# A hybrid decoder layer on eight cores: tokens stationary in the feed-forward part, weights streamed in records of 512 columns

## The chip, the cores and the metric

The kernel runs on the 8 cores of one Trainium2 chip. Each core computes a whole inference step of its own share: 128 prompt tokens and one sample token. The metric is the device time of the slowest core in microseconds (us).

## What is computed

One decoder layer has a mixer (an RWKV-7 recurrence and gated linear attention, both read from one input projection) and a feed-forward part. The change touches only what follows the mixer's merged output:

```python
h = h + mix.astype(h.dtype)                      # mix = merged @ w_o
xn = rmsnorm(h, params['norm_ffn'][l])
gate, up = split_cols(xn @ params['ffn_w_gu'][l], (FFN_HIDDEN, FFN_HIDDEN))
h = h + ((jax.nn.silu(gate) * up) @ params['ffn_w_down'][l]).astype(h.dtype)
...
y = rmsnorm(h, params['norm_final'])
```

The model width is 1024, the hidden width 2816, everything is float32. Per core the rows of `h` are 128 prompt tokens (1024 over 8 cores) and one of the 8 sample tokens.

## The kernel before

Every engine has its program written out by hand, and semaphores order them. In the part in question activations lie by channels: `H`, `X2`, `SQ` and `HID` have the channel on the partitions, in tiles of 128 channels, and 129 columns (`NO` = 128 prompt tokens and the sample token). `KT` = 8 tiles make the model width, `FT` = 22 the hidden width.

TensorE computes units. A unit (`unit`, `UNITS` = 8 + 44) is one output tile of 128 channels: 8 fp32 products, weights 128 x 128 stationary, 129 columns moving, accumulated in one of four PSUM banks (`NB`). Units 0 to 7 are the output projection from `MG`, the merged mixer output; then `mean_square(0)` adds up squares with a matrix of ones; units 8 to 51 are gate and up tiles in turn. Down is 8 output tiles of 22 products each in banks 5 and 6, then `mean_square(1)`. All these matmuls go through the helper at L579, all activations through L1069.

VectorE adds the residual to a unit (L1743, one instruction per unit, `H` = bank x 0.5 + `HX`), scales by the inverse root mean square and the gain (`X2`, L1747), multiplies silu(gate) by up (L1752), adds down to `H` (L1756) and normalises for the output (L1759). ScalarE computes the squares, the inverse root by logarithm and exponential, and silu. `unit` waits before unit u for the release of unit u - 4's bank; for the output projection that is the sum at L1743.

Weights stream from HBM. SP's queue has 16 slots `UR` of 512 KB, which lie over the mixer's input buffers, for `w_o` and `w_gu`, and four slots `DR` of 1408 KB, over the mixer's weight buffers, for `w_d`. After the last value projection of the mixer, at about 888 us, SP issues 16 transfers (L489): all of `w_o` and 8 of gate/up. Each further one waits for `unit_done`; the first four of `w_d` (L492) go out behind transfer 24, the others (L495) when their slot is read. At the end SP stores eight pieces of `yT` (L498). POOL waits for `merged`, the semaphore of the finished mixer, and then loads the residual input `HX` (L567). VectorE waits for it ahead of its first sum.

The order of the mixer before is by hand too: pairs of heads whose projections are put between the steps of the recurrence. The diff there only merges semaphores of weight loads that are never in use at the same time (`gw_loaded` and `pw` become `weights_loaded`, with counts that go on from 4).

Of the kernel before, what the change touches and what calls it, by code (L numbers as in the profile page):

```python
# [38 lines left out]
GH = 4  # L39
# [77 lines left out]
NU, ND, NB = 16, 4, 4  # L117
UNITS = KT + 2 * FT
# [46 lines left out]
def hybrid_step(nc, xT, xo, gains, consts, w_lo, w_glo, mu_lo, w_gla, w_gla2, glapar, w_pair, par,  # L165
                gla_s, wkv_s, w_o, w_gu, w_d, yT, shT, wkvp, glap, wkvs, glas):
    with ExitStack() as ctx:
# [145 lines left out]
        UR = [at(xh_at + D * j, D) for j in range(NU)]  # L313
        assert NU * D <= mg_at
        DR = [at(wb_at + F * j, F) for j in range(ND)]
        assert wb_at + ND * F <= par_at
# [3 lines left out]
        RS = at(take(NO), NO)  # L320

        slot_loaded = [sem(f"slot{j}_loaded") for j in range(NU)]
        x_loaded, u_loaded = slot_loaded[0:KT], slot_loaded
# [14 lines left out]
        gw_loaded = {part: sem(f"gla_weights_{part}_loaded") for part in ("A2", "B", "V", "K", "Q")}  # L338
# [14 lines left out]
        pw = {part: sem(f"pair_weights_{part}_loaded") for part in "LKRVG"}  # L353
# [27 lines left out]
        h_loaded = sem("h_loaded")  # L381
        d_loaded = [sem(f"down{j}_loaded") for j in range(ND)]
        unit_done, down_done = sem("unit_done"), sem("down_done")
# [3 lines left out]
        silu_ready, hid_ready = sem("silu_ready"), sem("hidden_ready")  # L387
        y_ready, yn_ready = sem("residual_ready"), sem("y_ready")
# [12 lines left out]
        def _(sp):  # L401
# [83 lines left out]
            for u in range(UNITS):  # L485
                if u >= NU:
                    sp.wait_ge(unit_done, u - NU + 1)
                src = w_o[u, :, :] if u < KT else w_gu[(u - KT) // 2, :, (u - KT) % 2 * D:((u - KT) % 2 + 1) * D]
                sp.dma_start(UR[u % NU], src).then_inc(u_loaded[u % NU], 16)  # L489
                if u == NU + KT:  # L490
                    for m in range(ND):
                        sp.dma_start(DR[m], w_d[m, :, :]).then_inc(d_loaded[m], 16)  # L492
            for m in range(ND, KT):
                sp.wait_ge(down_done, m - ND + 1)
                sp.dma_start(DR[m % ND], w_d[m, :, :]).then_inc(d_loaded[m % ND], 16)  # L495
            for kt in range(KT):
                sp.wait_ge(yn_ready, kt + 1)
                sp.dma_start(yT[kt, :, :], X2[:, kt, :]).then_inc(stored, 16)  # L498
# [78 lines left out]
        def _(pe):  # L577
# [451 lines left out]
            def unit(u, x):  # L1029
                pe.wait_ge(u_loaded[u % NU], 16 * (u // NU + 1 + (u % NU < KT)))  # L1030
                if u >= NB:
                    taken(u - NB)
# [831 lines left out]
```

## Time and profile before

| | us |
|---|---|
| three runs | 1102.77, 1129.05, 1099.33 (median 1102.77) |
| the profiled execution, as a run | 1102.76 |
| its span on the slowest core (core 3), first to last instruction | 1101.0 |
| spans of the eight cores | 1085.6 to 1101.0 |

A profile comes from one execution and shows the slowest core. Engines are PE (TensorE, matmuls), PEld (its weight loads, which may overlap matmuls), DVE (VectorE), ACT (ScalarE), POOL (GpSimd) and SP, whose queue issues DMAs. An fp32 matmul of the program appears as two LDWEIGHTS and two MATMUL instructions, a transpose as one of each. MATMUL ends are modelled, so starts are the safer reading. PEclk is the granted share of TensorE's clock (1.00 is 2.4 GHz, 0.50 is 1.2 GHz). A releaser is what ended an engine's idle time.

### The profile page before, as it was taken

Reading aid. Unit: us, or ns where it says so; the run is one execution under the profiler, and the core shown is the slowest. Engines: PE = TensorE matmul, PEld = TensorE weight load, DVE = VectorE, ACT = ScalarE, POOL = GpSimd, SP = SyncE. Lnnn points to the kernel's source line nnn. Section 1 sums busy time; section 2 is a strip of 40 time slices with the busy share of each in tenths; the row PEclk is TensorE's granted clock in tenths of the full one; section 3 lists DMA queues with packets and bytes.
Section 4 is the critical chain, followed back from the end, with each engine's and each line's share of the span. In section 5 each row is a group of like instructions: output and inputs, shape, how many; then the busy total and the mean of one; then the engine's idle time right before and its main releaser. Section 6 shows DMA issues by size and latency. Waiting matters only on the chain.

```text
span 1101.0 us, 27237 instructions; the slowest of 8 cores (1085.6 to 1101.0 us)
## 1 busy us (share of the span) xinstructions
PE 1000.1 (91%) x12400; PEld 888.7 (81%) x12400; DVE 471.9 (43%) x1043; ACT 321.6 (29%) x552; POOL 147.3 (13%) x86
## 2 busy tenths in 40 slices
PE   6799999998898999899899999999999947789997
PEld 3789989898798698598688688688787846689996
DVE  0933333433263564555554555565555542210001
ACT  4452423332541441441431441332323300110010
POOL 0300000001131211211311211320320210000000
PEclk9799999999899899899899799899899975699999
DMA  8310303111211111120121130130320163379641
GB/s 261 114 59 25 106 24 106 46 66 56 57 28 41 61 37 31 60 43 26 61 42 25 61 63 5 62 64 2 81 45 2 27 196 131 103 244 332 251 166 66
DMA packets 73620, 90.23 MB, mean 82 GB/s; under 512 B 54160, under 2 KB 56416, under 8 KB 71328
## 3 DMA queue, kind: packets, MB, share of 16 engines
q1 hardware_dynamic: 72416, 85.84, 25.9%
q0 software_dynamic: 1088, 2.64, 0.8%
q8 instruction: 98, 1.61, 0.6%
q14 instruction: 18, 0.15, 0.0%
HBM read 80.06 MB, written 8.40 MB: 80 GB/s over the span
## 4 chain that ended last, share of the span: by engine, by line
PE 80%; DVE 8%; issue 5%; ACT 3%; DMA 3%; SPq 1%; DVEq 0%; ACTq 0%
PE bank L579 78%; ACT phase L1069 1%; DMA phase<-in_w_glo 1%; PE bank L876 1%; DVE phase L1551 1%; DMA gram_relay<-phase 1%; DVE phase L1546 1%; DVE phase L1562 1%; DVE phase L1421 1%; DMA phase<-gram_relay 1%; ACT L1065 1%; PE bank L852 1%; SPq L410 1%; DVE phase L1712 1%; PE bank L840 0%
## 5 line engine op out<-in xcount | busy, mean ns | idle before, releaser
L579 PEld LDWEIGHTS bank<-phase 64*64 64x64 f32 (+2 forms) x4504 | 180.1, 144 | 89.6 <-issue 41.5
L579 PE MATMUL bank<-phase 64*64 64x64 f32 (+3 forms) x4504 | 223.5, 237 | 27.8 <-DVE phase L1562 17.1
L579 PE MATMUL bank<-phase,kept 64*64 64x64 f32 (+2 forms) x2368 | 212.0, 265 | 10.9 <-ACT phase L1069 7.9
L579 PEld LDWEIGHTS bank<-phase,kept 64*64 64x64 f32 (+1 forms) x2368 | 182.0, 168 | 26.4 <-issue 7.3
L579 PE MATMUL bank<-x_parts,wk_high 128*128 128x342 f32 x624 | 154.7, 331 | 14.6 <-DVE x_parts L1405 10.2
L579 PE MATMUL bank<-kept 128*128 128x129 f32 (+3 forms) x752 | 135.0, 319 | 17.7 <-ACT phase L1069 8.4
L579 PEld LDWEIGHTS bank<-kept 128*128 128x128 f32 (+1 forms) x752 | 101.8, 200 | 32.4 <-DVE kept L1672 8.2
L579 PEld LDWEIGHTS bank<-x_parts,wk_high 128*128 128x128 f32 x624 | 106.6, 191 | 19.4 <-issue 10.7
L1069 ACT ACTIVATE phase<-bank,kept 128x342 f32<-128x342 f32 (+2 forms) x120 | 62.0, 536 | 186.7 <-PE bank L579 182.3
L579 PE MATMUL bank<-kept,phase 64*64 64x64 f32 (+2 forms) x2072 | 93.8, 231 | 20.0 <-issue 19.5
L579 PE MATMUL bank<-x_parts,wv_high 128*128 128x342 f32 x384 | 106.5, 362 | 0.0
L579 PEld LDWEIGHTS bank<-kept,phase 64*64 64x64 f32 (+2 forms) x2072 | 86.3, 146 | 24.1 <-issue 22.4
L579 PE MATMUL bank<-wv_high,x_parts 128*128 128x256 f32 (+1 forms) x544 | 100.3, 284 | 1.6 <-ACT phase L1149 1.6
L579 PE MATMUL bank<-x_parts,wk_low 128*128 128x342 f32 x312 | 100.5, 322 | 0.0
L1069 ACT ACTIVATE phase<-phase 128x1025 f32<-128x1025 f32 (+4 forms) x93 | 76.8, 836 | 80.0 <-DVE phase L1756 37.7
L1069 ACT ACTIVATE phase<-bank 128x512 f32<-128x512 f32 (+1 forms) x102 | 45.3, 478 | 144.3 <-PE bank L579 94.4
L579 PEld LDWEIGHTS bank<-wv_high,x_parts 128*128 128x128 f32 (+1 forms) x544 | 80.9, 182 | 3.5 <-ACT phase L1149 2.0
L579 PE MATMUL bank<-wv_low,x_parts 128*128 128x256 f32 (+1 forms) x288 | 79.2, 280 | 0.0
L579 PEld LDWEIGHTS bank<-x_parts,wv_high 128*128 128x128 f32 x384 | 67.9, 203 | 5.7 <-issue 0.5
L1562 DVE SCALAR_TENSOR_TENSOR phase<-bank,phase 128x64 f32<-128x64 f32 x128 | 36.0, 282 | 78.0 <-PE bank L579 76.7
L579 PE MATMUL bank<-x_parts,wv_low 128*128 128x342 f32 x192 | 64.4, 335 | 0.0
L579 PEld LDWEIGHTS bank<-x_parts,wk_low 128*128 128x128 f32 x312 | 59.5, 191 | 0.0
(150 smaller groups left out, 959.6 us busy)
## 6 DMA issues: line engine op xcount, KB each, us to landing
kept<-in_w_gu SPq DMA_DIRECT2D x44, 512.0 KB, 18.7
kept<-in_w_pair SPq DMA_DIRECT2D x32, 512.0 KB, 4.8
kept<-in_w_d SPq DMA_DIRECT2D x8, 1408.0 KB, 9.4
kept<-in_w_gla SPq DMA_DIRECT2D x8, 1024.0 KB, 6.9
phase<-in_xT SPq DMA_DIRECT2D x8, 513.0 KB, 8.6
kept<-in_w_gla SPq DMA_DIRECT2D x8, 512.0 KB, 6.4
gram_relay<-phase SPq DMA_DIRECT2D x16, 256.0 KB, 3.9
kept<-in_w_o SPq DMA_DIRECT2D x8, 512.0 KB, 9.1
```

The costliest lines, as they stand in the source:

```text
L410: sp.dma_start(GPAR, glapar[:, :]).then_inc(par_loaded, 16)
L579: return nc.tensor.matmul(out, lhsT, rhs, start=start, stop=stop)
L852: last = nc.tensor.transpose(bank[QUERIES_BANK[hf]][:, c * CR:(c + 2) * CR], AR0[:, cc:cc + 2, :].rearrange("p c t -> p (c t)"), IDF)
L876: last = nc.tensor.transpose(bank[TOKENS_BANK[m]][:, c * P:(c + 1) * P], src[:, (4 * (m % 2) + c) * P:(4 * (m % 2) + c + 1) * P], IDF)
L1065: nc.scalar.add_instruction(mybir.InstLoadActFuncSet(name=nc.get_next_instruction_name(), act_func_set_id=which, ins=[], outs=[]))
L1069: return nc.scalar.activation(out, in_, func, bias=bias, scale=scale)
L1421: ins = V_.scalar_tensor_tensor(dst[:, c0:c0 + m], bank[b][:, 0:m], rest, t0[:, c0:c0 + m], ALU.mult, ALU.add)
L1546: V_.scalar_tensor_tensor(K, K, par1(P_KK), EM, ALU.mult, ALU.mult).then_inc(kk_ready, 1)
L1551: V_.tensor_tensor(AR0, K[:, 0:T].rearrange("p (c t) -> p c t", t=CR), EP[:, :, 0:CR], ALU.mult).then_inc(ar_ready, 1)
L1562: V_.scalar_tensor_tensor(SS[(c + 1) % 2], bank[3][:, 0:HD], DC[:, c:c + 1], NS[:, c, :], ALU.mult, ALU.add).then_inc(s_ready, 1)
L1712: last = V_.tensor_tensor(of_parity(NS, hf), src, each(decay, CR), ALU.mult)
```

## The change

In the feed-forward part the operands change sides. The normalised tokens `X2[:, kt, 0:128]` become the stationary operand, and the weights stream as moving operand, 512 columns (256 of gate, 256 of up) per product. A step j (`NJ` = 11) has 8 products into one bank and gives 256 hidden columns by tokens. ScalarE takes silu of the gate half, VectorE multiplies, and TensorE transposes the result back by two 128 x 128 transposes (`turned`), so that ScalarE can put it into `HID` as stationary operand of down. Down adds up 22 x 2 products of 512 columns in banks 6 and 7, into which eight products with the identity have put `H`, by tokens, while the second normalisation is computed.

The sample token is no longer a column of these products. VectorE multiplies each record of 512 weight columns by the token's value per channel (one scalar per partition) and accumulates in `ACC`, 8 records per step; TensorE adds up the 128 partitions by four products per step with one column of ones as moving operand. In down VectorE does the same with 20 records of 1024 columns (`ACD`); the last two come by 16 one-column products on TensorE, and 8 more add up `ACD`.

Weights now come in tiles of 1 MB through 14 slots: 8 over the mixer's inputs, issued as early as the old ones were, and 6 over its weight buffers, which wait for `merged`. A slot of gate/up or down is free when both TensorE (`tile_used`) and VectorE (`tile_summed`) have read it. POOL also loads the final gain as a row (`GROW`, 512 KB) behind `HX`. The output is normalised by tokens from the two PSUM banks and stored in two pieces of 256 KB and one small one. The host arranges weights and outputs to suit.

The diff without host arrangement, declarations and the merged semaphores:

```diff
@@ block.sync
-            for u in range(UNITS):
-                if u >= NU:
-                    sp.wait_ge(unit_done, u - NU + 1)
-                src = w_o[u, :, :] if u < KT else w_gu[...]
-                sp.dma_start(UR[u % NU], src).then_inc(u_loaded[u % NU], 16)
...
+            for n in range(TILES):
+                slot, old = n % TILE_SLOTS, n - TILE_SLOTS
+                if n == FROM_X:
+                    sp.wait_ge(merged, NP)
+                if old >= GU0:
+                    sp.wait_ge(tile_used, old - GU0 + 1)
+                    sp.wait_ge(tile_summed, old - GU0 + 1)
+                elif old >= 0:
+                    sp.wait_ge(out_done, 2 * old + 2)
+                sp.dma_start(WT[slot], w_o[n, :, :] if n < GU0 else w_gu[n - GU0, :, :] if n < DOWN0 else
+                             w_d[n - DOWN0, :, :]).then_inc(slot_loaded[slot], 16)
+            for hf in range(2):
+                sp.wait_ge(yn_ready, hf + 1)
+                sp.dma_start(yt[:, hf * 512:(hf + 1) * 512], YT[:, hf * 512:(hf + 1) * 512]).then_inc(stored, 16)
+            sp.wait_ge(yn_ready, 3)
+            sp.dma_start(ys[:, :], YS).then_inc(stored, 16)
@@ block.gpsimd
             pool.dma_start(HX, xo.rearrange("k p n -> p k n")).then_inc(h_loaded, 16)
+            pool.dma_start(GROW, gain_row[:, :]).then_inc(gain_loaded, 16)
@@ block.tensor
+            def gate_up(j):
+                if j >= 2:
+                    pe.wait_ge(hid_tok, j - 1)
+                for q in range(2):
+                    w = tile(GU0 + 2 * j + q)
+                    for k in range(4):
+                        kt = 4 * q + k
+                        last = mm(bank[j % 2][:, 0:512], X2[:, kt, 0:OWN], w[:, k * 512:(k + 1) * 512],
+                                  kt == 0, kt == KT - 1)
+                    last.then_inc(tile_used, 1)
+
+            def turned(j):
+                pe.wait_ge(hid_tok, j + 1)
+                if j >= 2:
+                    pe.wait_ge(hid_ready, j - 1)
+                for b in range(2):
+                    last = nc.tensor.transpose(bank[2 + j % 2][:, b * P:(b + 1) * P], HT[j % 2][:, b * P:(b + 1) * P], IDF)
+                last.then_inc(turned_done, 1)
+                pe.wait_ge(tile_summed, 2 * j + 2)
+                if j >= 2:
+                    pe.wait_ge(cols_hid, j - 1)
+                for b in range(4):
+                    last = mm(bank[4 + j % 2][:, b:b + 1], ACC[j % 2][:, b * P:(b + 1) * P], ONES[:, 0:1], True, True)
+                last.then_inc(cols_done, 1)
...
+            for kt in range(KT):
+                mm(bank[6 + kt // 4][:, kt % 4 * P:kt % 4 * P + P], H[:, kt, 0:OWN], IDF, kt % 4 == 0, False)
             pe.wait_ge(xn2_ready, KT)
-            for u in range(KT, UNITS):
-                unit(u, X2)
...
+            for j in range(NJ):
+                gate_up(j)
+                if j:
+                    turned(j - 1)
+            for ft in range(FT):
+                if ft == 4:
+                    turned(NJ - 1)
+                if ft % 2 == 0:
+                    pe.wait_ge(hid_ready, ft // 2 + 1)
+                    w = tile(DOWN0 + ft // 2)
+                if ft == FT - 1:
+                    pe.wait_ge(cols_hid, NJ)
+                    for g in range(2):
+                        for m in range(KT):
+                            mm(bank[5][:, m:m + 1], w[:, g * D + m * P:g * D + m * P + P],
+                               HID[:, SUMMED + g, OWN:NO], g == 0 and m == 0, False)
+                    pe.wait_ge(tile_summed, GU_TILES + DOWN_TILES - 1)
+                    for m in range(KT):
+                        last = mm(bank[5][:, m:m + 1], ACD[:, m * P:m * P + P], ONES[:, 0:1], False, m == KT - 1)
+                    last.then_inc(cols_done, 1)
+                for hf in range(2):
+                    c = ft % 2 * D + hf * 512
+                    last = mm(bank[6 + hf][:, 0:512], HID[:, ft, 0:OWN], w[:, c:c + 512], False, ft == FT - 1)
+                if ft % 2:
+                    last.then_inc(tile_used, 1)
@@ block.scalar
+            def hidden_out(j):
+                act.wait_ge(turned_done, j + 1)
+                nc.scalar.copy(HID[:, 2 * j:2 * j + 2, 0:OWN], bank[2 + j % 2][:, 0:2 * P]...)
+                act.wait_ge(cols_done, j + 1)
+                f(SCO[j % 2], bank[4 + j % 2][:, 0:2], ACT.Silu).then_inc(cols_silu, 1)
...
+                f(SIL[j % 2], bank[j % 2][:, 0:2 * P], ACT.Silu).then_inc(silu_ready, 1)
...
+            for hf in range(2):
+                nc.scalar.activation(YT[:, hf * 512:(hf + 1) * 512], bank[6 + hf][:, 0:512], ACT.Square, bias=0.0,
+                                     scale=1.0, accum_out=SS3[:, hf:hf + 1]).then_inc(yt_sq, 1)
@@ block.vector
+            def scaled(acc, w, x, first):
+                if first:
+                    return V_.tensor_scalar(acc, w, x, None, ALU.mult)
+                return V_.scalar_tensor_tensor(acc, w, x, acc, ALU.mult, ALU.add)
+
+            def sample_sums(j):
+                if j >= 2:
+                    dve.wait_ge(cols_done, j - 1)
+                for q in range(2):
+                    w = tile(GU0 + 2 * j + q)
+                    for k in range(4):
+                        kt = 4 * q + k
+                        last = scaled(ACC[j % 2], w[:, k * 512:(k + 1) * 512], X2[:, kt, OWN:NO], kt == 0)
+                        if k < 3:
+                            step(last)
+                    last.then_inc(tile_summed, 1)
+                    dve.wait_ge(tile_summed, 2 * j + q + 1)
+            for j in range(NJ):
+                sample_sums(j)
+                dve.wait_ge(silu_ready, j + 1)
+                if j >= 2:
+                    dve.wait_ge(turned_done, j - 1)
+                V_.tensor_tensor(HT[j % 2], bank[j % 2][:, 2 * P:4 * P], SIL[j % 2], ALU.mult).then_inc(hid_tok, 1)
+                if j:
+                    sample_hidden(j - 1)
+            for ft in range(SUMMED):
+                if ft == 4:
+                    sample_hidden(NJ - 1)
+                if ft % 2 == 0:
+                    dve.wait_ge(cols_hid, ft // 2 + 1)
+                    w = tile(DOWN0 + ft // 2)
+                last = scaled(ACD, w[:, ft % 2 * D:ft % 2 * D + D], HID[:, ft, OWN:NO], ft == 0)
...
+            for hf in range(2):
+                V_.scalar_tensor_tensor(YT[:, hf * 512:(hf + 1) * 512], bank[6 + hf][:, 0:512], SS2[:, 0:1],
+                                        GROW[:, hf * 512:(hf + 1) * 512], ALU.mult, ALU.mult).then_inc(yn_ready, 1)
```

## Rows read from the trace of the kernel before

**Rows 1.** The page: span, and engines with busy us, share and instructions.
```profile
span 1101.0 us, 27237 instructions; the slowest of 8 cores (1085.6 to 1101.0 us)
PE 1000.1 (91%) x12400; PEld 888.7 (81%) x12400; DVE 471.9 (43%) x1043; ACT 321.6 (29%) x552; POOL 147.3 (13%) x86
```

**Rows 2.** The chain that ended last, from 949 us: start, us, what.
```profile
949.49 18.60 PE bank L579 x144
...
971.11 121.66 PE bank L579 x1072
```

**Rows 3.** Windows: stretch, length, busy us (instructions) by engine, clock, DMA, GB/s.
```profile
968.20:971.10 2.90, 0.00 (x0) 0.00 (x0) 2.19 (x8) 1.88 (x3) 0.00 (x0) 1.00 0.58 223
971.10:975.00 3.90, 3.89 (x20) 3.89 (x21) 0.00 (x0) 0.16 (x1) 0.00 (x0) 0.56 0.00 0
975.00:1000.00 25.00, 25.00 (x227) 25.00 (x226) 2.05 (x7) 1.94 (x8) 0.00 (x0) 1.00 0.96 304
```

**Rows 4.** Timeline of the end: start, us, engine, line, operation, out<-in, count, idle.
```profile
1091.00 0.29 DVE L1756 TENSOR_TENSOR phase<-bank,phase 128x129 f32<-128x129 f32 x1 [4.62 <-PE bank L579]
...
1093.92 3.66 SPq L498 DMA_DIRECT2D out_yT<-phase  x8
```

**Rows 5.** Timeline of TensorE from 13.6 us, wide fp32 MATMULs at full clock.
```profile
13.22 10.23 PE L579 MATMUL bank<-phase,kept 128*128 128x342 f32 x35
```

**Rows 6.** Timeline from 118.9 us, one-column MATMULs between wide ones.
```profile
119.31 0.40 PE L579 MATMUL bank<-wv_high,x_parts 128*128 128x256 f32 x2
...
119.55 0.28 PE L579 MATMUL bank<-wv_low,x_parts 128*128 128x256 f32 x1
119.55 0.53 PEld L579 LDWEIGHTS bank<-phase 128*128 128x128 f32 x4
119.67 0.50 PE L579 MATMUL bank<-phase 128*128 128x1 f32 x4
...
120.03 0.48 PE L579 MATMUL bank<-wv_high,x_parts 128*128 128x256 f32 x2
```

**Rows 7.** Timeline of TensorE from 314.4 us: transposes (L840 and L852).
```profile
314.55 0.60 PE L840 MATMUL bank<-kept,phase 128*128 128x128 f32 x4
314.98 0.38 PE L852 MATMUL bank<-kept,phase 128*128 128x128 f32 x2
```

**Rows 8.** VectorE's groups, 626 to 632 us: busy us, mean ns, idle us.
```profile
L1546 DVE SCALAR_TENSOR_TENSOR phase<-phase,kept 128x1025 f32<-128x1025 f32 x1 | 1.3, 1279 | 0.0
```

**Rows 9.** VectorE's groups of the whole span.
```profile
L1747 DVE SCALAR_TENSOR_TENSOR phase<-phase,kept 128x129 f32<-128x129 f32 x8 | 2.2, 348 | 2.2 <-ACT phase L1069 2.2
L1491 DVE TENSOR_TENSOR phase<-bank,phase 128x256 f32<-128x256 f32 x32 | 13.6, 425 | 4.6 <-PE bank L579 1.8
L1517 DVE SCALAR_TENSOR_TENSOR kept<-bank,kept 128x1 f32<-128x1 f32 x8 | 1.7, 210 | 0.0
```

**Rows 10.** Timeline from 944 us: dependent VectorE instructions, residual input, first and fourth sum.
```profile
947.77 0.30 DVE L1591 TENSOR_TENSOR kept<-kept 128x129 f32<-128x129 f32 x1 [1.98 <-ACT kept L1069]
948.10 0.35 DVE L1592 TENSOR_SCALAR kept<-kept 128x129 f32<-128x129 f32 x1
...
949.73 0.92 POOL L567 DMA_DIRECT2D phase<-in_xo  x1 [5.22 <-DVE kept L1595]
...
955.34 0.56 DVE L1743 SCALAR_TENSOR_TENSOR phase<-bank,phase 128x129 f32<-128x129 f32 x2 [5.90 <-DMA phase<-in_xo]
...
959.18 0.29 DVE L1743 SCALAR_TENSOR_TENSOR phase<-bank,phase 128x129 f32<-128x129 f32 x1 [1.49 <-PE bank L579]
```

**Rows 11.** ScalarE's groups of the whole span, as in rows 9.
```profile
L1069 ACT ACTIVATE phase<-bank 128x512 f32<-128x512 f32 x64 | 34.7, 595 | 13.9 <-PE bank L852 8.2 <-PE bank L876 5.7
```

**Rows 12.** DMA issues, 110 to 116 us: count, size, us to landing.
```profile
kept<-in_w_gla SPq DMA_DIRECT2D x2, 1024.0 KB, 6.8
out_glap<-phase POOLq DMA_DIRECT2D x1, 128.0 KB, 5.7
```

**Rows 13.** DMA issues, 264 to 276 us.
```profile
out_glap<-phase POOLq DMA_DIRECT2D x1, 128.0 KB, 2.0
```

More of the change, by code:

```diff
@@ L310, in hybrid_step @@
         TG = at(take(NO), NO)
[L313 to L316, printed above, removed]
+        WT = [at(xh_at + TW * j, TW) for j in range(FROM_X)]
+        WT += [at(wb_at + TW * j, TW) for j in range(TILE_SLOTS - FROM_X)]
+        assert FROM_X * TW <= mg_at and wb_at + (TILE_SLOTS - FROM_X) * TW <= par_at
         o = PHASE
@@ L320, in hybrid_step @@
         RS = at(take(NO), NO)
-        slot_loaded = [sem(f"slot{j}_loaded") for j in range(NU)]
-        x_loaded, u_loaded = slot_loaded[0:KT], slot_loaded
+        ACC = [at(take(512), 512) for _ in range(2)]
+        ACD = at(take(D), D)
+        SIL, HT = [at(take(2 * P), 2 * P) for _ in range(2)], [at(take(2 * P), 2 * P) for _ in range(2)]
+        SCO = [at(take(2), 2) for _ in range(2)]
+        GROW, YT = at(take(D), D), at(take(D), D)
+        YS, SQS, SS3, SS2 = at(take(KT), KT), at(take(KT), KT), at(take(3), 3), at(take(2), 2)
+        slot_loaded = [sem(f"slot{j}_loaded") for j in range(TILE_SLOTS)]
+        x_loaded = slot_loaded[0:KT]
         ones_loaded, con_loaded, par_loaded = sem("ones_loaded"), sem("con_loaded"), sem("par_loaded")
@@ L379, in hybrid_step @@
         smp_new, smp_out = sem("sample_state_ready"), sem("sample_out_done")
-        h_loaded = sem("h_loaded")
-        d_loaded = [sem(f"down{j}_loaded") for j in range(ND)]
-        unit_done, down_done = sem("unit_done"), sem("down_done")
+        h_loaded, gain_loaded = sem("h_loaded"), sem("gain_row_loaded")
+        out_done, tile_used, tile_summed = sem("out_unit_done"), sem("tile_used"), sem("tile_summed")
         h_ready, sq2, ms_done, ms_ln = sem("h_ready"), sem("squares_ready"), sem("mean_square_done"), sem("ms_log_ready")
@@ L502, in _ @@
             sp.wait_ge(sw_stored, 16)
[L503 removed]
+            sp.wait_ge(stored, 16 * 3)
         @block.gpsimd
@@ new lines, in _ @@
+            pe.wait_ge(merged, NP)
+            for m in range(KT):
+                out_unit(m)
+            for kt in range(KT):
+                pe.wait_ge(sq2, kt + 1)
+                last = mm(bank[4][:, 0:NO], ONES, SQ[:, kt, :], kt == 0, kt == KT - 1)
+            last.then_inc(ms_done, 1)
+            pe.wait_ge(h_ready, KT)
+            for kt in range(KT):
+                mm(bank[6 + kt // 4][:, kt % 4 * P:kt % 4 * P + P], H[:, kt, 0:OWN], IDF, kt % 4 == 0, False)
+            pe.wait_ge(xn2_ready, KT)
@@ L1748, in _ @@
                                         ).then_inc(xn2_ready, 1)
[L1749 to L1756 removed]
+            dve.wait_ge(xn2_ready, KT)
@@ new lines, in _ @@
+            for ft in range(SUMMED):
[5 more added lines that the diff above has]
+                last = scaled(ACD, w[:, ft % 2 * D:ft % 2 * D + D], HID[:, ft, OWN:NO], ft == 0)
+                if ft % 2 == 0:
+                    step(last)
+                else:
+                    last.then_inc(tile_summed, 1)
+                    dve.wait_ge(tile_summed, GU_TILES + ft // 2 + 1)
@@ L1854 @@
     r = [{k: np.asarray(one["out_" + k]) for k in outs} for one in res]
-    y = np.stack([one["yT"].reshape(D, NO).T for one in r])
+    y = np.stack([np.concatenate([one["yt"], one["ys"].T.reshape(1, D)], 0) for one in r])
     sh = np.stack([one["shT"].transpose(2, 1, 0).reshape(2, D) for one in r])
```

171 lines of the change are left out of this document (85 added, 86 removed).

## The prediction

> **What bounds the kernel now.** I read the page first: the span is 1101.0 us, and TensorE is busy for 91% of it [rows 1]. The execution took 1102.76 us as a run, so 1.76 us lie around the span; the median of the runs shown is 1102.77 us, so a sum made against this execution needs no correction. Then I read the chain of waits from 949 us on, since the diff touches nothing ahead of `merged`. It is TensorE almost without a break: 18.60 us for the output projection and first mean square, 3 us on ScalarE and VectorE, and one piece of 121.66 us that holds all of gate/up, down and the last mean square [rows 2]. Third came the stages one by one: DMA share and rate, busy engines and clock [rows 3]. VectorE works 2.05 of 25 us there and the DMA engines are nearly full, but TensorE has no gap, so it waits for no weight. The stretch is therefore priced by what TensorE executes, and everything else counts only if it gets later than TensorE.
>
> **What TensorE loses.** From 971.11 us to the sum that follows the last down product at 1091.00 us [rows 2, 4] are 119.9 us for 528 products (2 x 22 x 8 gate/up, 8 x 22 down). Each is fp32 and runs as two MATMULs; each of these streams 129 columns. In the steady stretch 227 of them fill 25 us, 0.11 us each [rows 3]. The first 3.9 us are at half the granted clock (1.2 instead of 2.4 GHz) after 3.0 us in which TensorE did nothing [rows 3]; 20 MATMULs there instead of 35 cost about 1.7 us.
>
> **What TensorE gets.** (a) 88 + 44 products of 512 columns. The nearest row is fp32 with 342 columns: 35 MATMULs in 10.23 us, the last lasting 0.45 of it, so 9.78/34 = 0.288 us each, 0.84 ns per column [rows 5]. 512 columns give 0.431 us, 0.86 us per product, 113.7 us in all. Before, (119.9 - 1.7)/528 is 0.224 us per product, 118.2 us; that is a gain of only 4.5 us, because a MATMUL of 129 columns already takes 0.87 ns per column: its weight load is hidden.
> (b) The sample token leaves the moving operand, where it was one column of 129, and returns as products whose moving operand is one column: 4 per step of 256 hidden columns (44), and 16 + 8 at the end of down, 68 in all, 136 MATMULs, each with its own 128 x 128 weight load. The trace has such a run: four one-column MATMULs, four weight loads in 0.53 us, and 0.48 us from one wide MATMUL's start to the next (119.55 to 120.03) where 0.12 is usual (119.31 to 119.55 for two) [rows 6]. So each costs between 0.09 (0.36/4) and 0.112 us (a MATMUL of 129 columns above, whose load it includes). I take 0.112, since here the runs are 8 and 48 long and their loads have nothing to hide behind: 136 x 0.112 = 15.2 us.
> (c) 22 transposes of 128 x 128 in one MATMUL each: four take 0.43 us [rows 7], so 22 x 0.109 = 2.4 us.
> (d) H is put into the two result banks by 8 identity products, 16 x 0.112 = 1.8 us. They stand in the 3.0 us in which TensorE waited for X2 [rows 2], so they cost nothing; if X2 came at once they would cost their 1.8 us. They shorten the silence ahead of the half-clock stretch from 3.0 to 1.2 us. Whether the clock still falls no row says: the bounds are 0 and 1.7 us lost as before; I take 0, as the value of the stretches that no silence precedes [rows 3].
> The sum is 113.7 + 15.2 + 2.4 = 131.3 us against 119.9: 11.4 us more.
>
> **VectorE, newly loaded.** Per step it multiplies and accumulates 8 records of 512 columns by one scalar per partition. Rows: 348 ns for 129 columns, 1279 ns for 1025 [rows 8, 9], 1.04 ns per column, so 0.746 us for 512, and 0.035 us until the next instruction that waits for it can start (947.77, 0.30 long, to 948.10) [rows 10]. 8 x 0.78 = 6.25; hidden product of 256 from PSUM 0.425 [rows 9]; a small product 0.21 [rows 9]; together 6.95 us with their gaps. TensorE needs 16 x 0.431 + 2 x 0.109 + 8 x 0.112 = 8.0 us per step. VectorE is hidden with 1 us to spare, and a lag is harmless for a step, because TensorE turns step j-1 after the products of step j. In down it sums 20 records of 1024, 20 x 1.31 = 26 us, beside 21 x 1.72 = 36 us on TensorE. ScalarE has three short instructions per step, each under the 0.6 us of 512 columns [rows 11].
> The Trainium skill (Vector Engine (DVE) Microarchitecture Reference, Points that are easy to get wrong) says that scalar-tensor-tensor with two SBUF sources that are not bf16 runs at half throughput. Here 1025 fp32 columns from two SBUF tiles took 1279 ns, under 1.25 ns each, so no run here shows it; its time is the second rival.
>
> **Weights.** A step consumes two tiles of 1.05 MB in 8.0 us, 262 GB/s, and down one in 3.44 us, 305 GB/s; the trace shows 304 GB/s over 25 us [rows 3]. Six tiles are issued at `merged`, four more during the output projection; with the four loaded early some ten stand ready when gate/up begins, and up to 14 later. I cost it at nothing; the 29 tiles issued from 949.5 us on would have to come at under some 205 GB/s to be late (30.4 MB in 148 us).
>
> **The residual input.** This is the step that is moved past something: SP now waits at its ninth tile for `merged` and then issues six tiles at once, just when POOL, waiting for the same, issues HX. Before, HX had the DMA engines to itself: issued at 949.73, used at 955.34. TensorE must have the first sum before its fifth unit, and VectorE's fourth sum, which waited for TensorE, started at 959.18 [rows 10]. So 3.6 us of delay are free. A POOL transfer of 128 KB took 5.7 us to land with a 1024 KB transfer of SP under way, 2.0 us alone [rows 12, 13]: 3.7 us later. HX is four times that size, so I add an estimated 1 us of sharing: 4.7 us late, a stall of 1 us. Bounds: nothing (served before the tiles), and 13 us (behind all six: 6.3 MB at 304 GB/s is 20.7 us, so it lands near 972). GROW goes behind HX and is needed only at the end. Behind the wait for HX in VectorE's queue stand all eight sums; TensorE's units 5 to 8 wait for the first four of them, and ScalarE's squares and the mean square for all.
>
> **The end.** Before: 1091.0 to 1101.0, 10.0 us, with 8 stores that take 3.66 us to issue [rows 4]. After: two squares of 512 from PSUM (0.595 each [rows 11]), add, logarithm and exponential at 0.21 each plus gaps, two products of 512 from PSUM (0.75 each, priced as VectorE's records): 3.5 us; then one issue and a landing. From the last old issue at about 1097.1 to the end are 3.9 us; with larger pieces I take 4.4. 7.9 us, so 2.1 less. The sample's way to its store (three short instructions) runs beside the last two products.
>
> Sum: +11.4 + 1 - 2.1 = +10.3 us, **1113 us**. Differences below 2%, 22 us here, can hardly be told from none by a measurement of this kernel.
>
> **The rivals.**
> 1. HX waits for all six tiles. For it: the POOL row that was late by a whole transfer [rows 12, 13]. Against it: HX is issued within 0.3 us of the first tile, and its own start was quick [rows 10]. It decides from a landing after 958.9 us on, one for one; at 972 the output projection is 13 us longer, 12 more than in my sum: 1125 us, and a fall of the clock behind such a silence adds 1.7. In between lie 1114 to 1125. The Trainium skill (DMA: Bandwidth & Descriptors, Queues, rings and completion order) has the engines take turns between queues by whole packets of descriptors; by that HX, with many small pieces, needs several turns and lands somewhere in that span. The direction agrees with [rows 12].
> 2. VectorE becomes the bound. At double the time per column a record of 512 takes 1.28 us, a step 8 x 1.31 + 0.7 = 11.2 us against 8.0: 11 x 3.2 = 35 us, and down gives 20 x 2.4 = 48 us against 36, 12 more: some 1160 us. It starts to decide at 0.91 us per record, 1.05 us above TensorE's step spread over eight. The column price in [rows 8] speaks against it. This one is slower by over 2%.
> 3. One-column products are cheaper than their weight loads, because these run under the MATMUL before. At nothing for all 136 it gives 1098 us; the row's lower bound 0.09 gives 1110. Against it: a one-column MATMUL covers no load, and four loads did take 0.53 us [rows 6].
> 4. The clock falls: in the 5.4 us of one-column products at the end, or still at 971. Each costs about 1.7 us [rows 3]: 1115 to 1117.
>
> **Chances.** My forecast (1108 to 1119, from the bounds of the one-column price, HX up to 6 us, the clock) 0.62; rival 1 beyond that 0.18, a third of it above 1124.8; rival 2 0.06; rival 3 0.09; rival 4 beyond the range of the first 0.04; a gain over 2% 0.01, as it would need 22 us from a stretch whose columns alone take 113.7 of 119.9. Slower by over 2%: 0.06 + 0.06 + 0.01 for mishaps of the clock, 0.13; within 2%: 0.86. The range 1104 to 1124 leaves out rival 2, a third of rival 1 and the lowest of rival 3.
>
> **What would show it.** Steps of 8.0 us on TensorE with no wait for VectorE; weight loads with 512-column MATMULs every 0.43 us; runs of eight loads of 0.11 us between them and one of 48 before the last two products; records of 0.75 us on VectorE; DVE's wait for `in_xo` between 8 and 12 us; 8 us from the last product to the end. I am wrong if steps are longer than 8.3 us (look whether TensorE waits for `tile_summed` or a tile), if the fifth unit starts after 962 us, or if the clock in the steps is below full.

## The result, and the profile after

The changed kernel takes 1124.59 us in the median of four runs (1123.23 to 1126.90), the kernel before 1105.16 (four runs): a ratio of 1.0178, 95% interval 1.0145 to 1.0212. In some runs of any kernel (the 1129.05 us of the kernel before counts as one) the cores of a die take some per cent longer at a lower granted clock; medians here are of all runs, ratios without those. The change is slower. The ratio is within 2%, though its interval reaches beyond; the time is 0.6 us beyond the upper end of the forecast's range and 11.6 us above its 1113.

The page of the profiled execution, its span and its engines' busy us, share and instructions, against [rows 1]:

```profile
span 1121.3 us, 26101 instructions; the slowest of 8 cores (1104.0 to 1121.3 us)
...
PE 1013.6 (90%) x11768; PEld 837.2 (75%) x11768; DVE 554.2 (49%) x1141; ACT 323.1 (29%) x560; POOL 147.0 (13%) x87
```

The slowest core is now core 7. Its chain of waits from 948 us on (start, us, what), against [rows 2]:

```profile
948.40 16.36 DMA phase<-in_xo
...
965.23 11.67 PE bank L597 x80
...
979.93 14.00 PE bank L597 x32
993.93 0.22 PE bank L1068 x2
994.15 7.76 PE bank L597 x24
...
1073.95 40.98 PE bank L597 x128
1114.96 1.27 ACT phase L1433 x4
```

Before, this stretch was TensorE alone. Now its first piece is a transfer: the residual input `HX`, 16.36 us from issue to use. Behind it the steps are as the forecast had them, 0.22 + 7.76 = 7.98 us each. The timeline around that wait (start, us, engine, line, operation, count, idle time before and its releaser), against [rows 10]:

```profile
948.13 27.33 SPq L509 DMA_DIRECT2D kept<-in_w_gu  x10
...
948.16 9.89 PE L597 MATMUL bank<-kept 128*128 128x129 f32 x64 [2.51 <-DVE kept L1669]
948.40 0.91 POOL L584 DMA_DIRECT2D phase<-in_xo  x1 [5.23 <-DVE kept L1669]
...
964.79 0.89 DVE L1817 SCALAR_TENSOR_TENSOR phase<-bank,phase 128x129 f32<-128x129 f32 x4 [16.68 <-DMA phase<-in_xo]
...
965.23 9.87 PE L597 MATMUL bank<-kept 128*128 128x129 f32 x64 [7.18 <-DVE phase L1817]
...
976.73 1.95 PE L597 MATMUL bank<-kept,phase 128*128 128x128 f32 x16
...
979.93 1.55 PE L597 MATMUL bank<-kept,phase 128*128 128x512 f32 x3 [1.25 <-DVE phase L1821]
```

SP issues its six tiles from 948.13 on, POOL `HX` 0.27 us later. TensorE computes its first four units (64 MATMULs), then has no free bank for 7.18 us, because VectorE's first sum waits for `HX`. The 16 MATMULs at 976.73 are the identity products. The windows of that core (stretch, length, busy us and instructions of PE, PEld, DVE, ACT, POOL, then the granted clock, the DMA share and GB/s), against [rows 3]:

```profile
955.00:965.20 10.20, 3.05 (x28) 2.86 (x26) 0.41 (x3) 0.08 (x1) 0.00 (x0) 0.75 0.97 271
965.20:976.70 11.50, 11.47 (x80) 11.50 (x81) 1.65 (x7) 2.07 (x8) 0.00 (x0) 0.77 1.00 339
980.00:994.00 14.00, 14.00 (x35) 6.30 (x36) 11.74 (x17) 0.42 (x2) 0.00 (x0) 1.00 0.96 324
994.00:1074.00 80.00, 80.00 (x265) 41.24 (x263) 61.43 (x96) 8.18 (x31) 0.00 (x0) 1.00 0.62 222
1074.00:1107.00 33.00, 33.00 (x104) 16.74 (x103) 20.67 (x17) 1.82 (x3) 0.00 (x0) 1.00 0.00 1
1107.00:1115.00 8.00, 8.00 (x27) 5.93 (x26) 0.17 (x1) 0.25 (x2) 0.00 (x0) 0.50 0.00 0
```

Read the clock column. It is at half in parts of the first two stretches, late in the silence and behind it; full through the steps, where TensorE has no gap; and at half again in the last 8 us. The timeline of the end shows what TensorE does there, against [rows 4]:

```profile
1103.87 4.01 PE L597 MATMUL bank<-phase,kept 128*128 128x1 f32 x32
...
1107.75 7.17 PE L597 MATMUL bank<-kept,phase 128*128 128x1 f32 x20
...
1114.96 0.60 ACT L1433 ACTIVATE phase<-bank 128x512 f32<-128x512 f32 x1 [3.15 <-PE bank L597]
...
1115.45 0.20 ACT L1433 ACTIVATION_READ_ACCUMULATOR phase<-bank 128x1 f32 x1
...
1117.08 1.41 DVE L1881 SCALAR_TENSOR_TENSOR phase<-bank,phase 128x512 f32<-128x512 f32 x2 [0.60 <-ACT phase L1124]
1117.86 1.00 SPq L513 DMA_DIRECT2D out_yt<-phase  x2
```

The closing run of 48 one-column MATMULs starts at 1103.87 behind wide products, without a pause of TensorE, and from 1107.0 on the granted clock is at half. (A line goes by the shape of its first MATMUL: the 20 of the second are 16 one-column ones and the four of 512 columns of the last two products.) The groups by shape (count, busy us, mean ns, idle us) show the new instructions, against [rows 8, 9, 11]:

```profile
L1833 DVE SCALAR_TENSOR_TENSOR phase<-kept,phase 128x512 f32<-128x512 f32 x77 | 57.9, 752 | 2.7
L1833 DVE SCALAR_TENSOR_TENSOR phase<-kept,phase 128x1024 f32<-128x1024 f32 x19 | 24.4, 1285 | 0.6
...
L1858 DVE TENSOR_TENSOR phase<-bank,phase 128x256 f32<-128x256 f32 x11 | 4.7, 424 | 12.7 <-ACT phase L1124 12.7
...
L1881 DVE SCALAR_TENSOR_TENSOR phase<-bank,phase 128x512 f32<-128x512 f32 x2 | 1.4, 748 | 0.6 <-ACT phase L1124 0.6
```

**The account of the slowest cores.** By the forecast's own borders (core 3 before, core 7 after): `HX` is issued 1.3 us earlier (949.73, 948.40); from the output projection's start to the first product of gate/up 31.8 us instead of 21.6, +10.2; from there to the end of down 135.0 instead of 119.9, +15.1; from there to the end 6.3 instead of 10.0, -3.7. Together +20.3, which is 1121.3 - 1101.0.

**The account over all cores.** The slowest core is also whichever mixer was late: `HX` is issued anywhere from 929 to 955 us, in versions whose mixers are the same. The stages are therefore better compared as means over the eight cores of one profiled execution, worked out from the records of each. Stages and silences go from start to start, as the starts are the safer reading. Here the third stage ends with TensorE's last instruction, which before stands 1.5 us after the end of down, as a mean square still follows:

| mean of 8 cores, us | before | after | `hx_first` | `hx_on_sp` | `columns_spread` | `before_filled` |
|---|---|---|---|---|---|---|
| `HX` issue to first sum | 5.0 | 13.9 | 5.7 | 5.8 | 5.9 | 4.7 |
| longest silence of TensorE in the output projection | 0.4 | 5.3 | 0.4 | 0.4 | 0.4 | 0.4 |
| output projection to first product of gate/up | 21.4 | 28.3 | 21.2 | 21.4 | 21.6 | 21.6 |
| from there to TensorE's last instruction | 121.6 | 134.3 | 133.7 | 134.0 | 131.05 | 119.8 |
| of it at half clock | 4.0 | 6.6 | 5.4 | 5.9 | 0 | 0 |
| from there to the span's end | 8.6 | 6.5 | 6.5 | 6.5 | 6.5 | 8.4 |

After against before that is, from the unrounded means, +7.0 + 12.6 - 2.1 = +17.5 us; the rest of the spans' mean difference of 19.6 is a mixer that ends 2 us later, less than it varies between versions in which it is the same (mean issue of `HX` 937.7 us in `hx_on_sp`, 946.0 in `hx_first`).

### The profile page after: what moved, and what is told of

Same layout as the page of the kernel before. It is cut to its first block, busy times and chain, and to the rows that moved or that the text cites. A ratio compares the mean times of both kernels' runs of the same rounds, so it can differ in the third digit from the quotient of the medians.

```text
span 1121.3 us, 26101 instructions; the slowest of 8 cores (1104.0 to 1121.3 us)
## 1 busy us (share of the span) xinstructions
PE 1013.6 (90%) x11768; PEld 837.2 (75%) x11768; DVE 554.2 (49%) x1141; ACT 323.1 (29%) x560; POOL 147.0 (13%) x87
## 4 chain that ended last, share of the span: by engine, by line
PE 74%; DVE 9%; issue 7%; DMA 5%; ACT 2%; SPq 2%; POOL 0%; DVEq 0%; POOLq 0%
PE bank L597 72%; DMA gram_relay<-phase 2%; DMA phase<-in_xo 1%; DMA phase<-gram_relay 1%; DMA phase<-in_w_glo 1%; DVE phase L1625 1%; DVE phase L1620 1%; DVE phase L1636 1%; ACT phase L1124 1%; PE bank L894 1%; DVE phase L1495 1%; SPq L425 1%; DVE phase L1786 0%; ACT L1120 0%; DVE phase L1689 0%
## 5 line engine op out<-in xcount | busy, mean ns | idle before, releaser
L597 PE MATMUL bank<-kept,phase 64*64 64x64 f32 (+4 forms) x2456 | 227.5, 274 | 25.5 <-issue 23.8
L597 PE MATMUL bank<-phase 64*64 64x64 f32 (+3 forms) x4504 | 220.0, 235 | 26.8 <-DVE phase L1636 14.2
L597 PEld LDWEIGHTS bank<-phase 64*64 64x64 f32 (+2 forms) x4504 | 176.9, 141 | 89.4 <-issue 43.4
L597 PEld LDWEIGHTS bank<-kept,phase 64*64 64x64 f32 (+2 forms) x2456 | 152.2, 156 | 87.3 <-issue 84.2
L597 PE MATMUL bank<-x_parts,wk_high 128*128 128x342 f32 x624 | 155.1, 332 | 12.6 <-DVE x_parts L1479 8.1
L597 PE MATMUL bank<-kept 128*128 128x129 f32 (+3 forms) x752 | 139.2, 326 | 24.8 <-ACT phase L1124 7.9
L597 PE MATMUL bank<-phase,kept 64*64 64x64 f32 (+4 forms) x1330 | 92.9, 254 | 10.2 <-ACT phase L1124 10.2
L1124 ACT ACTIVATE phase<-phase 128x1025 f32<-128x1025 f32 (+5 forms) x86 | 74.1, 876 | 87.3 <-DVE phase L1874 35.4
L1124 ACT ACTIVATE phase<-bank 128x512 f32<-128x512 f32 (+3 forms) x102 | 45.3, 478 | 150.0 <-PE bank L597 100.4
L1833 DVE SCALAR_TENSOR_TENSOR phase<-kept,phase 128x512 f32<-128x512 f32 (+1 forms) x96 | 82.3, 857 | 3.4
L597 PEld LDWEIGHTS bank<-phase,kept 64*64 64x64 f32 (+1 forms) x1330 | 63.9, 148 | 26.1 <-issue 14.0
```

Source lines behind the costliest of these rows:

```text
L597: return nc.tensor.matmul(out, lhsT, rhs, start=start, stop=stop)
L1124: return nc.scalar.activation(out, in_, func, bias=bias, scale=scale)
L1833: return V_.scalar_tensor_tensor(acc, w, x, acc, ALU.mult, ALU.add)
```

## The experiments

The theory after the result: `HX` is late because SP's six tiles share the DMA engines with it; the rest of the excess is the clock. Rivals: `GROW` behind it, the layout of `HX`, another cause on its path.

**hx_first.** SP keeps its six tiles back until `HX` has landed.

```diff
                 if n == FROM_X:
                     sp.wait_ge(merged, NP)
+                    sp.wait_ge(h_loaded, 16)
```

> The changed kernel with one more wait: SP holds the six tiles that follow `merged` until the residual input HX has landed. Theory 1 (HX lands late because it waits behind the six tiles of SP's queue): HX is used some 5.6 us after its issue, as in the kernel before, on every core; TensorE has no gap after its fourth unit, and no half clock follows; the output projection with its mean square and X2 takes 21.6 us, as before; the gate/up tiles come 5.6 us later than now, and no step waits for one. Time 1112 to 1116 us, against 1124.6. Theory 2 (HX is late because GROW, 512 KB in POOL's own queue, shares its way): HX still takes over 10 us, and the time stays at 1121 to 1126. Theory 3 (the lateness costs little, and the 20 us are in the steps and at the end): HX comes early, and the time still is above 1120.

Measured: 1115.94 us in the median of four (ratio 1.0101, 1.0058 to 1.0143). Its stages are in the table. The timeline of its core 3:

```profile
945.05 15.99 PE L598 MATMUL bank<-kept 128*128 128x129 f32 x128 [2.51 <-DVE kept L1670]
945.29 0.91 POOL L585 DMA_DIRECT2D phase<-in_xo  x1 [5.22 <-DVE kept L1670]
...
952.78 8.62 SPq L510 DMA_DIRECT2D kept<-in_w_gu  x10
```

All 128 MATMULs of the output projection now stand in one piece. The stall is gone with the tiles, `GROW` still behind `HX`, and nothing is late for want of the weights, which on this core were held back 7.5 us.

**grow_late.** `GROW` is issued only when `HX` has landed.

```diff
             pool.dma_start(HX, xo.rearrange("k p n -> p k n")).then_inc(h_loaded, 16)
+            pool.wait_ge(h_loaded, 16)
             pool.dma_start(GROW, gain_row[:, :]).then_inc(gain_loaded, 16)
```

> The changed kernel, where POOL issues GROW only once HX has landed; SP's six tiles go out at `merged` as in the changed kernel. Theory 1 (behind SP's tiles): HX takes 8 to 17 us from issue to use, varying by core, and the time stays within 1119 to 1127. Theory 2 (behind GROW): HX takes under 8 us on all cores, and the time falls to 1112 to 1116.

Measured: a single run, 1120.33 us; `HX` takes 13.9 us, the silence 5.1, the output projection 28.5, all as in the changed kernel. `GROW` is not the cause.

**tiles_3 and tiles_1.** Three tiles, or one, go out at `merged`, and SP holds the others until `HX` has landed (the edit of `tiles_3`; in `tiles_1` it is `FROM_X + 1`).

```diff
+                if n == FROM_X + 3:
+                    sp.wait_ge(h_loaded, 16)
```

> The changed kernel, where SP issues three of the six tiles at `merged` and holds the other three until HX has landed. If HX waits for all that SP has issued by then (3.1 MB at 0.3 MB per us is 10 us), it is used 12 to 16 us after its issue on the late cores, near what six tiles give only if it never waited for more than three. If it takes turns with the tiles at a fixed ratio, the delay is cut to about half of that with six: used 10 to 12 us after its issue. If it waits for one tile at most, nothing changes against six tiles. Time 1114 to 1122.

> The changed kernel, where SP issues one of the six tiles at `merged` and holds five until HX has landed. With none HX was used 5.7 us after its issue (mean of the cores), with three 13.3, with six 13.9. If HX waits for what was issued by then, but overtakes after some three tiles, one tile (1.05 MB, 3.4 us) gives 8 to 10 us on the mean, most of it inside the slack of 9.2 us, and an output projection of 21 to 23 us. If any tile in flight slows HX for its whole length, it stays near 13 us and the output projection above 26.

Measured: with three `HX` takes 13.3 us (silence 4.7, output projection 27.4; a single run, 1124.65 us), with one 7.6 (silence 0.6, 21.5; 1117.18). So the delay does not go by tiles one for one up to six: one costs 1.9 us over `hx_first` (less than either expectation), three cost 7.6, six 8.3. It looks as if `HX` gets through after about three; the packets, under `hx_on_sp`, show how.

**hx_whole.** The host lays `HX` out so that each partition is one piece of 4128 bytes instead of eight of 516; the tiles are not held.

```diff
-            pool.dma_start(HX, xo.rearrange("k p n -> p k n")).then_inc(h_loaded, 16)
+            pool.dma_start(HX.rearrange("p k n -> p (k n)"), xo[:, :]).then_inc(h_loaded, 16)
```

> The changed kernel, but HX lies in memory so that each partition gets one piece of 4128 bytes instead of eight of 516. The six tiles go out at `merged` as in the changed kernel. If the lateness comes from turns by pieces (HX has 64 small pieces per DMA engine, a tile 8 large ones), HX is used under 9 us after its issue on all cores, and the output projection takes 21.6 to 23 us: 1112 to 1117. If HX waits for the bytes ahead of it, however it is cut, it takes 10 to 17 us as before, and the time stays at 1119 to 1127.

Measured: 10.8 us to the first sum, silence 2.3, output projection 24.8 (single run, 1121.70 us). That lies between the two expectations: a third of the 8.9 us of delay goes with the layout, two thirds stay. That a smaller number of turns saves it is not shown: in the trace both layouts move `HX` in 128 packets of 4128 bytes on POOL's queue.

**hx_on_sp.** `HX` is issued by SP, ahead of the six tiles on their queue; nothing is held, and the number of pieces is as in the changed kernel.

```diff
                 if n == FROM_X:
                     sp.wait_ge(merged, NP)
+                    sp.wait_ge(s_stored, 16 * NP)
+                    sp.dma_start(HX, xo.rearrange("k p n -> p k n")).then_inc(h_loaded, 16)
 @@ block.gpsimd
-            pool.dma_start(HX, xo.rearrange("k p n -> p k n")).then_inc(h_loaded, 16)
```

> The residual input HX is issued by SP, ahead of the six tiles and on their queue, in place of POOL's queue; nothing is held back for it. Theory A (HX is late because two queues share the engines while the tiles are under way): on one queue it goes first, so its issue to first use takes 5.5 to 6.5 us in the mean over the cores (5.0 in the kernel before, 13.9 in the changed one, 5.7 where SP waited for it), no gap in the output projection, 21.2 to 21.6 us from its start to the first step, and some 1116 us. Rival B (what follows on the engines delays it whatever the queue): 9 us or more, gaps of 2 us and more, 1119 to 1124 us.

Measured: 1111.18 us in the median of four (ratio 1.0107, 1.0023 to 1.0192). The timeline of its slowest core:

```profile
944.90 0.38 SPq L505 DMA_DIRECT2D phase<-in_xo  x1
...
945.32 12.52 SPq L511 DMA_DIRECT2D kept<-in_w_gu  x9
952.27 0.69 DVE L1818 SCALAR_TENSOR_TENSOR phase<-bank,phase 128x129 f32<-128x129 f32 x3 [7.39 <-DMA phase<-in_xo]
```

The tiles follow within half a microsecond, and `HX` takes 5.8 us in the mean with no silence on any core. So tiles that follow it on the same queue hardly hold it up: the same transfers cost 8 us more when `HX` goes out on POOL's queue, 0.27 us behind SP's first tile. Rival B falls, and theory A agrees. But the edit changes two things, the queue and the place ahead of the first tile; no run separates them.

The DMA packets in the traces show how the 8.9 us come about. Core 7 of the changed kernel, from the issue of `HX` at 948.40 to 954.10 and from there to 963.00 (queue, packets, MB, share of the engines; q1 is SP's queue, q0 POOL's):

```profile
q1 hardware_dynamic: 166, 1.24, 66.7%
...
q1 hardware_dynamic: 208, 1.53, 54.8%
q0 software_dynamic: 198, 0.76, 41.2%
```

For 5.7 us only SP's queue moves. Then packets of both queues pass side by side, those of `HX` (128 of 4128 bytes) and of `GROW` on one, those of the tiles (8 KB) on the other, until the last of `HX` at 962.9. In the mean of the cores, 1.27 MB of the tiles go ahead of the first packet of `HX` and 1.43 MB between its packets, 2.7 MB or 2.6 tiles together, and with three tiles it is the same 1.27 and 1.43: a fourth tile comes too late to delay `HX`. With one it is 1.0 MB. At the 304 GB/s of [rows 3], 2.7 MB are an estimated 8.9 us, which is the delay; with one tile the estimate is 3.4 against 2.6 measured. The Trainium skill (DMA: Bandwidth & Descriptors, Queues, rings and completion order) has each DMA engine take turns between queues, a packet of descriptors at a time. The trace agrees in direction: while the 128 packets of `HX` and 37 of `GROW` go, 175 of the tiles do (means of the cores). Ahead on SP's queue, `HX` starts after 1.5 us instead of 5.1, and 13 packets of the tiles pass between its own.

**before_down_early.** The kernel before, with one thing moved: its first four transfers of `w_d` (5.8 MB) are issued at `merged` instead of behind transfer 24.

```diff
-                if u == NU + KT:
+                if u == NU - 1:
+                    sp.wait_ge(merged, NP)
                     for m in range(ND):
```

> The kernel before, with one edit from the change's queue order: its first four transfers of `w_d` (5.8 MB) go out at `merged` instead of behind transfer 24. Theory 1 (whatever SP issues beside HX delays it): HX is used 11 to 17 us after its issue, TensorE stands still for 2 to 7 us after its fourth unit, and the output projection up to the first gate/up product takes 24 to 32 us on the cores against 21.4 on the mean; the run is 3 to 10 us above the kernel before. Rival (the tiles of 1 MB or the 14 slots of the new order are to blame): HX is used after 5 to 6 us and nothing changes.

Measured: a single run, 1109.55 us. On its slowest core:

```profile
945.93 3.65 SPq L493 DMA_DIRECT2D kept<-in_w_d  x4
...
946.20 0.92 POOL L568 DMA_DIRECT2D phase<-in_xo  x1 [5.22 <-DVE kept L1596]
...
961.41 0.89 DVE L1744 SCALAR_TENSOR_TENSOR phase<-bank,phase 128x129 f32<-128x129 f32 x4 [15.51 <-DMA phase<-in_xo]
...
961.85 10.03 PE L580 MATMUL bank<-kept 128*128 128x129 f32 x64 [6.41 <-DVE phase L1744]
```

The same wait and the same silence, without any of the new products: `HX` takes 14.3 us in the mean (5.0 before), the silence 5.7. The output projection and the stretch behind it together last 150.3 us instead of 143.0, +7.3.

**few_columns.** `hx_first`, with the 68 one-column products cut to 13.

```diff
-                for b in range(4):
-                    last = mm(bank[4 + j % 2][:, b:b + 1], ACC[j % 2][:, b * P:(b + 1) * P], ONES[:, 0:1], True, True)
+                last = mm(bank[4 + j % 2][:, 0:4], ACC[j % 2][:, 0:P], ONES[:, 0:4], True, True)
```

and likewise one product each in place of the 16 and the 8 at the end.

> hx_first with the one-column products cut from 68 to 13: each step's four become one (its four columns all take the sum of the first 128), and the 24 at the end of down become two, so the sample token's output is not what the reference computes; VectorE's sums and all waits stay. If each of the 55 left out costs two MATMULs of 0.112 us, 12.3 us go from the stretch between the first step and the end: 133.7 us (mean of hx_first's cores) to about 121, and as the closing run is gone the clock does not fall there, another 1 us on the mean: 119 to 122. Steps of 7.3 us. If their loads ran under other products, the stretch falls by under 4 us.

Measured: a single run, 1099.11 us; 118.76 us from the first product to TensorE's last instruction, the same on every core, at full clock throughout. That is just below the expected 119 to 122, as the clock gave back more than the 1 us put in for it (2.6, see `columns_spread`). Two steps of its slowest core (the transposes are 7.31 us apart, 0.67 less than in the changed kernel, for six MATMULs fewer):

```profile
985.83 0.38 PE L1069 MATMUL bank<-kept,phase 128*128 128x128 f32 x2
...
993.14 0.38 PE L1069 MATMUL bank<-kept,phase 128*128 128x128 f32 x2
```

**columns_spread.** `hx_first`, with the 16 one-column products of the last two tiles of `HID` set two by two ahead of down's tiles 10 to 17, so that the closing run holds only the 8 that add up `ACD` (the lines that go at the end are left out here).

```diff
+                if 10 <= ft < 18:
+                    if ft == 10:
+                        pe.wait_ge(cols_hid, NJ)
+                        w_end = tile(DOWN0 + DOWN_TILES - 1)
+                    g, m0 = (ft - 10) // 4, (ft - 10) % 4 * 2
+                    for m in (m0, m0 + 1):
+                        mm(bank[5][:, m:m + 1], w_end[:, g * D + m * P:g * D + m * P + P],
+                           HID[:, SUMMED + g, OWN:NO], g == 0 and m == 0, False)
```

> hx_first with the 16 one-column products of the last two hidden tiles set two by two ahead of the down products of tiles 10 to 17, instead of all at the end; the 8 that add up VectorE's sums stay at the end, everything else too. If the long run of one-column products is what lets the clock fall before the end, the clock now stays full to the last down product on all cores, and the stretch from the first step is 131 to 132 us on all of them instead of 132.7 to 135.6: on the mean 1.5 to 2.5 us less. If the clock falls for another reason, the stretch stays at 133.7 on the mean. Time about 1114.

Measured: 1112.26 us in the median (ratio 1.0062, 1.0036 to 1.0088). From the first product of gate/up to TensorE's last instruction the clock stays full on every core, and 131.05 us is the same on all eight. The one-column products now stand between the wide ones; the last line is the window of the end on the slowest core, its clock at 1.00 where it was 0.50:

```profile
1088.71 0.50 PE L598 MATMUL bank<-phase,kept 128*128 128x1 f32 x4
1089.08 1.96 PE L598 MATMUL bank<-kept,phase 128*128 128x512 f32 x4
...
1092.00:1104.10 12.10, 12.10 (x45) 6.60 (x43) 0.17 (x1) 0.25 (x2) 0.00 (x0) 1.00 0.01 1
```

The same number of MATMULs in another order saves 2.6 us in the mean (133.7 to 131.05). Against `few_columns` it prices a one-column MATMUL: (131.05 - 118.76)/110 = 0.112 us.

**before_filled.** The changed kernel has two things that need none of its products: identity products that fill the gap ahead of gate/up, and fewer stores. This is the kernel before with both.

```diff
+            for kt in range(KT):
+                mm(bank[7][:, 0:P], H[:, kt, 0:P], IDF, True, True)
 @@ block.sync
-            for kt in range(KT):
-                sp.wait_ge(yn_ready, kt + 1)
-                sp.dma_start(yT[kt, :, :], X2[:, kt, :]).then_inc(stored, 16)
+            for kt in range(0, KT, 4):
+                sp.wait_ge(yn_ready, kt + 4)
+                sp.dma_start(yT[kt:kt + 4, :, :].rearrange("k p n -> p k n"), X2[:, kt:kt + 4, :]).then_inc(stored, 16)
```

> The kernel before with two small edits: eight identity products of H into a bank that nobody reads, in the 3 us in which TensorE waits for X2 (the records of the changed kernel show the clock full behind such products), and the sample output stored in two transfers of four tiles instead of eight of one. Theory: what the change gains outside its products can be had without them. Gate/up starts at the full clock, so from the first product to the last some 1.7 us less on each core, 121.6 to 119.9 us in the mean; from the last product to the span's end 8.6 us in the mean becomes 6.5 to 7; together 3 to 4 us less, a ratio of 0.997. Rival: the identity products delay the first gate/up product (they stand in TensorE's queue ahead of the wait for X2) and the clock falls all the same, so that only the end's 2 us remain, a ratio of 0.998; or the clock stays but the closing sums are unchanged because the last store, not its issue, sets the end: 1.7 us, 0.9985.

Measured: 1101.28 us against 1104.65 (ratio 0.9974, 0.9949 to 0.9998). The timeline of its slowest core:

```profile
964.23 1.95 PE L579 MATMUL bank<-kept,phase 128*128 128x128 f32 x16
967.42 7.75 PE L579 MATMUL bank<-phase,kept 128*128 128x129 f32 x67 [1.25 <-DVE phase L1749]
```

Behind [rows 3]'s half-clock start stood 20 MATMULs in 3.9 us; here 67 take 7.75, at full clock, and the stage falls from 121.6 to 119.8 us in the mean. The end stays (8.6, 8.4): two large stores are issued sooner than eight small ones, and their last bytes land as late. That is the second rival written down, and the measured ratio, a little better than its 0.9985, has it within its interval. This version beats both kernels, by an amount at the edge of what can be measured.

## Why the prediction was wrong

**The step that failed** is "The residual input": "so I add an estimated 1 us of sharing: 4.7 us late, a stall of 1 us". The mechanism and its direction were named there and in rival 1; the size was wrong. `HX` came 8.9 us late in the mean, not 4.7. The stall was 5.3 us in the mean and 7.2 of idle time on core 7, and there the clock fell to half (960.2 to 970.4 on core 7, of which 5.2 us are work, 2.6 lost). The output projection became 7.0 us longer, 10.2 on the slowest core. Rival 1 was what happened, with 0.18 of the chance: not its extreme, in which `HX` waits for all six tiles, but the span of 1114 to 1125 below it. The flaw is in how a row was carried over: [rows 12, 13] show a POOL transfer taking 5.7 us instead of 2.0 beside SP's, and I added the 3.7 us to a transfer four times as large. As a ratio, 2.85 x 5.0 us gives 14.2, close to the 13.9 measured, but that is a fit after the fact: with one tile under way `HX` took 7.6. What the traces show is the bytes that pass first, 2.7 MB. The quick start of `HX` in [rows 10], held against rival 1, was no evidence: in that execution SP's next transfer went out 3.6 us behind `HX`, and none ahead of it was still under way.

**TensorE's term** held: 131.3 us forecast, 131.05 where the clock stays full. Steps take 7.98 us (8.0), one-column MATMULs 0.112 (0.112), and the wide products and transposes alone, 118.76 - 26 x 0.112, 115.9 (116.1). Rival 3 falls.

**The clock in the closing run** was rival 4, at 0.04 (beyond the forecast's own range) and 1.7 us. On core 7 down ended 135.0 us after the first product, 3.7 more than 131.3; in the mean `columns_spread` gives back 2.6. The rival named the place, but took its price from [rows 3], a fall behind a silence, whereas here TensorE never paused. The other half of that rival, a fall at the start of gate/up, did not come: the identity products kept the clock at 1.00 and cost nothing.

**VectorE** held: a record of 512 takes 752 ns (746 forecast), one of 1024 1285, the hidden product 424 (425) and an output half from PSUM 748, and TensorE waits for it in no step (80.00 us busy of 80.00). The Trainium skill (Vector Engine (DVE) Microarchitecture Reference, Points that are easy to get wrong) would have it at half throughput with two fp32 sources in SBUF; the trace does not agree, as 512 columns take 752 ns with both sources in SBUF and 748 with one in PSUM. Rival 2 falls. **Weights** held at nothing: TensorE has no gap in the steps.

**The end**: 6.3 us against 7.9. The chain from the last product to the last scaled half took the 3.5 us forecast (1114.96 to 1118.49); issue and landing took 2.8 instead of 4.4.

For the slowest cores the forecast of +10.3 becomes: +9.2 in the output projection beyond the 1 us, +3.7 for the closing clock, -1.6 for the end and -1.3 for an earlier mixer, +20.3.

What stays open: why the first packet of `HX` goes only when some 1.3 MB of the tiles have gone, whether the queue or the place on it decides, and why fewer packets of the tiles (137 instead of 175) pass between those of `HX` in `hx_whole`; and why on some cores the closing run loses its clock for 3.4 us and on others for 8 to 9 (`hx_first` has five and three of them).

## What to carry to other kernels

A transfer that everything waits for should be first on the queue that carries the bulk, or the bulk be held until it has landed; it should not go out on another queue beside the bulk. Price the sharing by the bytes that will pass ahead of it and between its packets, not as a constant. Making the moving operand wider gains little where narrow products already hide their weight loads: here that was worth some 4 to 5 us (118.2 before, 113.5 after, by the measured 115.9 less 2.4 for the transposes), and the one column taken out came back for 15. Set products of one column between wide ones, and fill a short gap of TensorE with harmless products if what follows is long.

## What the hardware showed that was not expected

- `HX` on POOL's queue, issued 0.27 us behind the first tile of SP's, moved its first packet after 5.1 us instead of 1.6, when 1.27 MB of the tiles had gone.
- A run of 48 one-column MATMULs brought the granted clock to 0.50 without a pause of TensorE; with 32 of them set four at a time between wide ones, and 16 left at the end, it stayed at 1.00.
- Each ScalarE square that also sums its row is followed by an ACTIVATION_READ_ACCUMULATOR of 199 ns, which the forecast did not have.
- Two stores of 258 KB land 4.6 us after issue, eight of 64.5 KB 2.7 us: fewer issues, and the same end.
